# A decoder layer's first stage: page loads, x loads and TensorE's sums in another order

### What is the reference?

```python
mod = (c @ w_ada + b_ada)[:, None, :]
sh1, sc1, ga1, sh2, sc2, ga2 = jnp.split(mod, 6, axis=-1)
h = rmsnorm(x, g_pre_mix) * (1 + sc1) + sh1
z = h @ w_in
...
past_c = cache_c[page_table].reshape(Bd, P, 2, NSA_GROUPS, HEAD_DIM)
full_c = jnp.concatenate([past_c, kv_c], axis=1)
ck = compress(full_c[:, :, 0], *cmpk)
cv = compress(full_c[:, :, 1], *cmpv)
...
def compress(kv, w1, b1, w2, pe):
    ch = kv[:, :n_chunk * CMP_STRIDE].reshape(B, n_chunk, CMP_STRIDE, NSA_GROUPS, HEAD_DIM)
    w1r = w1.reshape(CMP_LEN, HEAD_DIM, CMP_HID)
    first = jnp.einsum('bnpgd,pdh->bngh', ch + pe[:CMP_STRIDE, None, :], w1r[:CMP_STRIDE])
    second = jnp.einsum('bnpgd,pdh->bngh', ch + pe[CMP_STRIDE:, None, :], w1r[CMP_STRIDE:])
    hid = jax.nn.gelu(first[:, :-1] + second[:, 1:] + b1)
    return jnp.einsum('bngh,hd->bngd', hid, w2)
```

### Which lines change?

The SyncE queue issues the pages of batches 4 and 6 right behind those of 0 and 2, ahead of the first two weight quads. The GpSimd queue issues x between the pages of batches 3 and 5. TensorE runs both sums of the first half, the first outputs and turns 4 to 7 ahead of the first conditioning product, and then the sums of the second half between the products and their turns. The orders of ScalarE and VectorE are set to match: the copies of the conditioning rows come later, the squares come in other groups, and the scalings stand together. Nothing is added or left out.

```diff
--- before.py
+++ after.py
@@ -406,12 +406,12 @@
             sp.wait_ge(pt_in, 16)
             load_past(sp, 0)
             load_past(sp, 2)
+            load_past(sp, 4)
+            load_past(sp, 6)
             load_quad(sp, 0)
             for b in range(2):
                 sp.wait_ge(turned[b], 2)
             load_quad(sp, 1)
-            load_past(sp, 4)
-            load_past(sp, 6)
             sp.wait_ge(m.w_used, 4)
             load_quad(sp, 2)
             sp.wait_ge(m.w_used, 8)
@@ -438,11 +438,11 @@
             pool.wait_ge(pt_in, 16)
             load_past(pool, 1)
             load_past(pool, 3)
-            load_past(pool, 5)
             xp = I["x_prompt"][0].rearrange("(i p) d -> p i d", p=P)
             for c in range(2):
                 pool.dma_start(xs[:, 4 * c:4 * c + 4, :], xp[:, 4 * c:4 * c + 4, :]).then_inc(x_in[c], 16)
             pool.dma_start(xs[0:ST, QT, :], I["x_sample"].rearrange("b s d -> (b s) d")).then_inc(x_in[2], 16)
+            load_past(pool, 5)
             load_past(pool, 7)
 
         @block.tensor
@@ -534,19 +534,17 @@
             for i in range(4):
                 turn(i)
             sums(0)
+            sums(1)
+            outs(0)
+            for i in range(4, 8):
+                turn(i)
             ada_product4(0)
-            sums(1)
+            sums(2)
             ada_turn4(0)
-            outs(0)
+            outs(1)
             ada_product4(1)
-            turn(4)
+            sums(3)
             ada_turn4(1)
-            turn(5)
-            outs(1)
-            turn(6)
-            turn(7)
-            sums(2)
-            sums(3)
             outs(2)
             ada_product4(2)
             for g in range(4):
@@ -664,31 +662,29 @@
             lay_out(3)
             spread(0)
             tanh(0)
-            rows4(0)
             spread(1)
+            lay_out(4)
             tanh(1)
-            keep4(0)
-            rows4(1)
-            lay_out(4)
-            keep4(1)
             lay_out(5)
-            squares(0, 4)
+            squares(0, 2)
             lay_out(6)
             lay_out(7)
+            squares(2, 4)
+            rows4(0)
             squares(4, 8)
             spread(2)
+            keep4(0)
             squares(8, 9)
+            rows4(1)
             tanh(2)
             act.wait_ge(ms_done, 3)
             act.activation(rstd, rec, ACT.Sqrt).then_inc(sqrt_done, 1)
             act.wait_ge(sqrt_done, 1)
-            scale(0)
-            scale(2)
+            for i in range(0, TT, 2):
+                scale(i)
             spread(3)
-            scale(4)
+            keep4(1)
             tanh(3)
-            scale(6)
-            scale(8)
             rows4(2)
             write_h(0)
             write_h(2)
@@ -799,26 +795,22 @@
             inner(1)
             write(0)
             hidden(1)
-            lay_out(4)
-            lay_out(5)
+            for i in range(4, 8):
+                lay_out(i)
+            inner(2)
             write(1)
-            modulate(0)
-            lay_out(6)
-            lay_out(7)
-            inner(2)
             hidden(2)
             dve.wait_ge(sq_done, TT)
             dve.tensor_scalar(ms, ss, 1.0 / D, EPS, ALU.mult, ALU.add).then_inc(ms_done, 1)
             dve.wait_ge(ms_done, 2)
             dve.reciprocal(rec, ms).then_inc(ms_done, 1)
             dve.wait_ge(sqrt_done, 1)
-            scale(1)
-            scale(3)
+            for i in range(1, TT, 2):
+                scale(i)
             inner(3)
+            modulate(0)
             write(2)
-            scale(5)
             hidden(3)
-            scale(7)
             for g in (1, 3, 5, 7):
                 write_h(g)
                 if g == 5:
```

### Where does the old version spend its time?

The page is one execution under the profiler, slowest core; times in us unless marked ns, Lnnn a source line. Parts: engine busy times, 40 slices in busy tenths (PEclk is TensorE's granted clock), DMA queues, the critical chain, the costliest instruction groups (busy, mean ns, idle before and its releaser), DMA issues. The chain is left out here.

```text
span 2243.0 us, 31408 instructions
## 1 busy us (share of the span) xinstructions
PE 2110.3 (94%) x11690; PEld 1719.9 (77%) x11690; DVE 910.8 (41%) x1801; ACT 450.7 (20%) x975; POOL 523.0 (23%) x522
## 2 busy tenths in 40 slices
PE   4799999999799999999999999999999999999996
PEld 3668887676466666888888777888888888788885
DVE  2442124672466666321212459433333333534545
ACT  2620001422255553100000135110101010000002
POOL 3021220023411114312120564222222222000121
PEclk9889999886899999999999999999999999999998
DMA  9521212455400000112120441121112111222422
GB/s 289 152 94 39 56 38 83 156 157 180 117 1 1 1 2 20 38 29 56 28 56 19 120 147 58 39 56 37 37 38 55 38 37 39 67 86 89 144 90 92
DMA packets 214219, 161.57 MB, mean 72 GB/s; under 512 B 30611, under 2 KB 200117, under 8 KB 213918
## 3 DMA queue, kind: packets, MB, share of 16 engines
q1 hardware_dynamic: 202876, 138.85, 21.3%
q0 software_dynamic: 5024, 18.45, 2.4%
q10 hardware_dynamic: 6210, 2.80, 0.6%
HBM read 146.47 MB, written 16.71 MB: 73 GB/s over the span
## 5 line engine op out<-in xcount | busy, mean ns | idle before, releaser
L3474 DVE TENSOR_TENSOR big<-big,ps 128x264 f32<-128x264 f32 x308 | 131.8, 428 | 352.9 <-PE ps L3122 351.3
L3122 PE MATMUL ps<-hT,ring 128*128 128x264 f32 x1056 | 252.1, 389 | 5.7 <-DVE big L3510 5.7
L3755 PE MATMUL ps<-big,ring 128*128 128x264 f32 x1056 | 239.5, 386 | 3.0 <-PEq L3983 2.4
L3122 PEld LDWEIGHTS ps<-hT,ring 128*128 128x128 f32 x1056 | 202.3, 192 | 41.1 <-ACT hT L3265 6.1
L3755 PEld LDWEIGHTS ps<-big,ring 128*128 128x128 f32 x1056 | 200.4, 190 | 38.3 <-issue 2.8
L3122 PE MATMUL ps<-big,ring 128*128 128x264 f32 x928 | 223.1, 389 | 4.3 <-PEq L3983 4.3
L210 PE MATMUL ps<-hT,ring 128*128 128x264 f32 x912 | 213.0, 391 | 3.9 <-PEq L3983 2.5
L210 PEld LDWEIGHTS ps<-hT,ring 128*128 128x128 f32 x912 | 175.2, 193 | 36.2 <-issue 4.1
L3122 PEld LDWEIGHTS ps<-big,ring 128*128 128x128 f32 x928 | 176.4, 191 | 34.5 <-issue 4.7
L210 PE MATMUL ps<-big,ring 128*128 128x264 f32 x816 | 184.7, 386 | 0.0
L210 PEld LDWEIGHTS ps<-big,ring 128*128 128x128 f32 x816 | 155.0, 190 | 26.5
(11 more groups left out here) (479 smaller groups left out, 2845.5 us busy)
## 6 DMA issues: line engine op xcount, KB each, us to landing
ring<-in_w_ada SPq DMA_DIRECT2D x36, 512.0 KB, 5.3
ring<-in_w_in SPq DMA_DIRECT2D x34, 512.0 KB, 5.1
ring<-in_w_ff_down SPq DMA_DIRECT2D x16, 1024.0 KB, 5.2
ring<-in_w_ff_gate SPq DMA_DIRECT2D x22, 512.0 KB, 4.0
ring<-in_w_ff_up SPq DMA_DIRECT2D x22, 512.0 KB, 5.2
ring<-in_w_out SPq DMA_DIRECT2D x16, 512.0 KB, 5.3
ring<-in_w_ff_down SPq DMA_DIRECT2D x8, 768.0 KB, 4.8
x_kept<-big SPq DMA_DIRECT2D x2, 2112.0 KB, 7.4
```

The lines of the kernel that those rows point to most:

```text
L3122: ins = pe.matmul(ps[:, b, 0:NH], w[:, k, :], cols[:, k, :], start=k == 0, stop=k == 3)
L3474: dve.tensor_tensor(to, x, ps[:, bank[j], 0:NH], ALU.add).then_inc(f_joined, 1)
L3755: ins = pe.matmul(ps[:, bank(n, j), 0:NH], w[:, k, :], cols[:, k, :], start=c == 0 and k == 0, stop=c == 2 and k == h - 1)
```

### How long did it take before?

| what | value |
|---|---|
| time, median of 3 runs | 2239.63 us (2238.24 to 2240.26) |
| the profiled execution, its own time | 2244.63 us |
| its span in the profile | 2243.0 us |
| TensorE busy | 2110.3 us, 94% |
| TensorE weight loads | 1719.9 us, 77% |
| VectorE busy | 910.8 us, 41% |
| ScalarE busy | 450.7 us, 20% |
| GpSimd busy | 523.0 us, 23% |
| mean granted TensorE clock | 0.965 |

### What was predicted before the run?

It took transfers until about 65 us and, inside that, TensorE's fixed order to bound the first stage; 16.65 us of waits removed less new waits and tail gave about -8.7 us, hence 2231 us, range 2226 to 2238.

### Did it help?

Faster: a run takes 0.55% less time than it did.

The changed kernel takes 2227.47 us (median of 6 runs, 2224.24 to 2236.76), the kernel before 2240.09 us (6 runs, 2238.24 to 2246.50): ratio 0.9945, 95% interval 0.9921 to 0.9968, so 12.6 us less. The profiled executions differ by more, 2222.6 against 2243.0 us of span.

A forecast was written before the change was run, and what follows sets the result against it.

The forecast's parts named there:

- four waits: First stage, TensorE's chain to the x turns: idle times of 7.46, 3.24, 3.91 and 2.04 us, together 16.65 us, counted as saved.
- The third conditioning product: Late in the first stage on TensorE: expected to start near 90 us instead of 100.17 us.
- 2.9 us ahead of the second sums: New TensorE wait: sums 1 follow sums 0 at once and wait for VectorE's bias and add, 39.4 to 42.24 us.
- 3 us ahead of the second group of turns: New TensorE wait: turn 5 waits about 3 us while VectorE finishes the hidden values behind a tanh after ScalarE's layout.
- 1.5 us ahead of the second product: New TensorE wait: the second conditioning product waits about 1.5 us for the copy behind the third spread.
- held all busy time constant: First stage: the change was said to move no bytes and remove no work; the sum has only waits and the tail.
- a tail as before, perhaps 0.5 us longer: Behind the third product: unchanged or 0.5 us longer, since the first modulation now follows the last inner step.
- sum of -8.7 us: First stage: -16.65 + 2.9 + 3 + 1.5 + 0.5 us; later stages start earlier by that and stay unchanged.
- pages 5 and 7 behind x: GpSimd's queue, strongest counter-case: pages land only at 65 to 70 us, TensorE idles as before, slower sums, 2240 us.

### Why was the prediction right, and which of its terms were off?

**The main cause.** The gain comes from two moves that only work together: the pages of batches 4 and 6 go out on SyncE's queue ahead of the weight quads, and TensorE does the page work ahead of the conditioning products, with the orders of ScalarE and VectorE changed to match. The start of the second stage shows it:

| start of the second stage | old engine orders | new engine orders |
|---|---|---|
| old queues | 123.69 us (before) | 124.41 us |
| new queues | 138.86 us | 107.76 us (changed) |

The new engine orders on the old queues stood 9.87 us for batch 4's pages and gave a ratio of 0.9997 to the time before (0.9978 to 1.0016); the new queues under the old engine orders stood 20.16 us for the first quad and made the kernel slower, by a ratio of 1.0083. Together they gave 0.9945 (0.9921 to 0.9968), 2227.47 against 2240.09 us. The first sums start at 32.2 to 35.8 us from trace to trace; counted from them the new engine orders alone shorten the first stage by 2.9 us (91.53 to 88.59) and both moves by 16.2 (to 75.36). The three engines' orders were only moved together, so what each of them gives is not shown.

**Direction, range and the main mechanism held.** The prediction was 2231 us, 2226 to 2238, by filling the time in which TensorE waited for transfers. It named four waits, of 7.46 us for the first weight quad, 3.24 and 3.91 us for ScalarE and 2.04 us for VectorE, 16.65 together; they are gone or replaced. The third conditioning product started at 89.33 us where it had said 90, but that close hit is in part luck: up to there it reckoned with 9.25 us less waiting and no faster work, and the traces show 7.32 us less waiting and 3.76 us of faster work.

**Its list of new waits was near, item by item less so.** It had 2.9 us ahead of the second sums (measured 2.98), 3 us ahead of the second group of turns (3.66) and 1.5 us ahead of the second product (none). It had not seen a wait of 2.02 us ahead of the last turns, where ScalarE now does two squares of x before it lays out the pages. With 0.18 and 0.48 us more, the new waits up to the third product are 9.33 us where it had 7.4. Its 0.5 us for a later modulation did not show: from the third product on the only waits are 1.05 us for ScalarE and the 2.72 us between the stages, and both had been there before.

**What it left out: TensorE's own work got faster.** It held all busy time constant. Between the first sums and the third product that time fell from 51.36 to 47.60 us. The first two conditioning products came behind waits of 7.46 and 3.24 us and took 3.63 and 3.64 us; at the new place, behind turns or sums, they take 1.92 each. The granted clock has two levels, 1.2 and 2.4 GHz; it was 0.52 of the full one over the 3.63 us and 1.00 over the 1.92 us. The Trainium skill, "TensorE: Matmul & The Clock Gate", section "Part 1: The HAM clock gate", says that the default state is throttled and activity releases it; the traces agree, with 3.63 us behind the idle time and 1.92 us once 48 spare transposes filled it. Those two products are 3.42 us of the faster work, but their clock alone did not bring the gain: with their waits filled in the kernel before, the second stage started only 1.3 us earlier and no change of the time is shown (0.9983, 0.9961 to 1.0005). The second product still started at 62.35 us (62.44 before), when its own weights landed, and the last turns still waited 3.91 us for ScalarE. The sums gave nothing on balance: the last ones went from 8.93 to 7.25 us and the second ones from 7.24 to 8.93, and all four take 30.66 us in either kernel.

**The term that was mis-sized: the tail.** The step "a tail as before, perhaps 0.5 us longer" failed. From the third product to the second stage the kernel before takes 23.52 us and the changed one 18.43, which is 5.09 us shorter. A wait of 2.13 us for ScalarE's copy of the conditioning rows is gone: with the scalings of x put back around the third spread a wait of 1.34 us comes back. The other 2.96 us are the same work at a higher clock (0.82 before, 1.00 now), 2.58 of them in the turns of x. In the kernel before two groups of these turns took 3.47 and 3.04 us behind short waits, and 1.97 us each in the one trace in which spare transposes filled those waits. That the waits lowered the clock is thus likely and not settled: with the wait of 1.34 us put back in the changed kernel, the turns behind it still took 1.97 us. So the sum of -8.7 us was too small: the first stage got 15.93 us shorter, 9.45 us by less waiting and 6.72 us by faster work, with the first sums starting 0.24 us later.

**Of the transfers, x was a side matter.** The prediction feared pages 5 and 7 behind x. In the changed kernel no turn waited for them, and with x put back behind page 5 the ratio was 0.9925 (0.9901 to 0.9949), no worse. The Trainium skill, "DMA: Bandwidth & Descriptors", section "Issuing engines are not separate DMA queues", says that transfers from any engine run on the same 16 DMA engines and interleave; the traces agree: with x issued at 31.47 instead of 21.83 us on GpSimd's queue, SyncE's queue needed 9.69 us instead of 11.84 to issue the pages of batch 6 and reached the first quad at 40.30 us instead of 42.70. The order within SyncE's queue did count: under the old engine orders, with 2 MB of pages put ahead of it (and x issued some 10 us earlier), the first quad landed at 62.19 instead of 46.87 us, with the DMA share at 1.05.

**What stays open.** The first stage got 15.93 us shorter in the profiled pair and the medians differ by 12.6 us; the interval of the ratio, 7 to 18 us, holds both, so nothing is shown to be given back later. The second stage took 265.5 to 265.9 us in three of the eight traces and 261.2 to 262.9 in the other five, with old and new orders in either group, and its first 25 us had a granted clock of 0.67 to 0.69 in the three and of 0.80 to 0.86 in the five; no edit was found to decide it. Stages three to six scatter from 844 to 858 us without relation to the edits. The 2.5 us that the second stage gave in the profiled pair are therefore not put down to the change.

### What carries over to other kernels?

An in-order queue and an in-order engine that feed each other are one schedule: moving either one alone gave nothing here or cost 0.8%, moving both gave 0.55%. Before a wait is priced, look at what stands behind it: here 6.72 of 15.93 us came from the same work at a higher clock, 3.42 of them in two products that had stood behind waits of 7.46 and 3.24 us. But add up all rows of a kind before one of them is called a gain: the last sums got 1.68 us faster and the second sums as much slower. A wait that disappears is worth its row only if the next semaphore in line, of batch 4's pages or of a squares group on ScalarE, is already up.

### What did the runs show of the hardware?

Work behind short gaps often ran at a lower clock, and not every time. In the kernel before, turns of x behind waits of 2.13 and 1.06 us took 3.47 and 3.04 us at granted clocks of 0.54 and 0.62; with the gaps filled by spare transposes they took 1.97 us at 1.00. In the changed kernel the last turns took 1.97 us behind a wait of 1.05 us, and with x at its old place 3.14 us behind the same wait. Sums behind a wait of 2.04 us took 8.93 us at a clock of 0.81; with only the queues changed they took 7.24 us at 1.00 behind an unfilled wait of 2.05 us, while the sums ahead of that wait were the slower ones, with 8.02 us at 0.90.

Spare work of no use can shorten a stage. The kernel before with three late fillers reached its second stage at 120.97 us instead of 123.69, although its first sums had started 2.2 us later; that is one trace, and no shorter kernel time is shown by it.
